# Sharing a stream of weight loads between two issuing engines in an eight-core decoder step

## The chip, the cores and the metric

The program runs on the 8 cores of one Trainium2 chip, one launch, with no exchange between cores. The metric is device microseconds of the slowest core, the median of several executions. All times, unless marked otherwise, are of that kind or of one profiled execution on its slowest core.

## What is computed

One decoder layer is applied to a prompt of 256 tokens and to 8 samples of 8 tokens each, in fp32, with shared weights. D_MODEL is 2048, D_FF 5632, D_IN about 10 thousand columns.

```python
z = rmsnorm(x, g_attn) @ w_in                    # GLA q,k,v,gate; FoX q,k,v,forget; two branch gates
o_gla = gated linear attention (4 heads)         # chunked recurrence, state per head
o_fox = forgetting attention (8 heads)           # prompt: causal; samples: paged past + themselves
merged = sigmoid(gate_a) * (o_gla @ w_pa) + sigmoid(gate_b) * (o_fox @ w_pb)
x = x + merged @ w_o
h = rmsnorm(x, g_ffn)
y = rmsnorm(x + (silu(h @ w_gate) * (h @ w_up)) @ w_down, g_final)
```

It also returns the new keys, values, log forget values and GLA states.

## The kernel before, in words

Each core owns 32 prompt tokens and one sample of 8 tokens, 40 columns of work in all, and reads every weight matrix once from HBM. So weights are what moves: they are cut on the host into **units** of 128 partitions x 1024 floats, 512 KB each, contiguous in HBM. `plan()` writes out by hand the order of the units, `PLAN`, 488 of them (numbered 0 to 487): first key tiles and blocks of the input projection (`w_key`, `w_gq`, `w_fox`, `w_gla`, `w_gates`), then `w_pa`, `w_pb`, `w_out`, and then for each of 11 blocks of the FFN 16 units of `w_gate_up` and 8 of `w_down`.

Every unit `u` goes into one of `RAW` = 16 buffers, `raw[:, u % 16, :]`. TensorE (PE) takes the units strictly in order: `multiply(u)` waits until `landed[u % 16]` has counted the unit's DMA, multiplies, and raises `units_done` by one. A buffer is free again when the unit that lay in it has been multiplied, so the load of unit `u` waits for `units_done >= u - 15`.

All 488 loads are issued in order by SyncE (SP) in one loop, `load(u)`, behind the four pieces of the transposed input `xT` (L403) and the narrow weights (L404). The load itself is L400. SP does nothing else until the results are stored.

The other engines walk the same list of steps `u = 0 .. UNITS + 7`. At each step a fixed set of helpers (`decays`, `tokens`, `gla`, `fox`, `jobs`, `ending`) does what is due at that step. ScalarE (ACT) has small activations: the rough reciprocal square roots at L490 and L491 (step 2), the softplus chains at L485 to L487 (steps 4 and 6), copies out of PSUM at L592 from step 12 on, the exponentials of the gates at L599, the silu of a gate block (L613), and the copies of turned activations (L627, L623). The last block of the projections frees PE's PSUM banks through these copies. Before its loop ACT issues three DMAs: `gains` (L649), `rules` (L657) and `resid` (L658). GpSimd (POOL) issues the GLA state, the paged keys and values and the smaller stores, through a DMA queue of its own (L437 to L467).

An instruction queue is served in order: what stands behind a wait on ACT waits too.

Of the kernel before, what the change touches and what calls it, by code (L numbers as in the profile page):

```python
# [56 lines left out]
RAW = 16  # L57
# [68 lines left out]
UNITS = len(PLAN)  # L126
# [94 lines left out]
def hybrid_step(nc, xT, x_tokens, page_rows, row_in_page, cache_kT, cache_v, cache_lf, state_gla, g_final, gains_in, rules_in, a2_in, w_narrow,  # L221
                w_key, w_gq, w_gla, w_fox, w_gates, w_pa, w_pb, w_out, w_gate_up, w_down, y_out, kT, v_prompt, v_sample, lfT, state_s, state_p):
    def source(u):
        kind, n, i = PLAN[u]
        if kind == "down":
            return w_down[8 * n + i]
        if kind == "key":
            return w_key[2 * n + i] if n < GH else w_fox[2 * (n - GH) + i]
        if kind == "gv":
            return w_gla[8 * n + i]  # L230
        if kind == "fv":
            return w_fox[2 * FH + 8 * n + i]
        if n < J_FQ:
            return w_gq[i]
        if n < J_R:
            return w_fox[2 * FH + 16 + 8 * (n - J_FQ) + i]
        if n < J_GATE_A:
            return w_gla[16 + 8 * (n - J_R) + i]
        if n < J_PA:
            return w_gates[8 * (n - J_GATE_A) + i]  # L240
        if n < J_PB:
            return w_pa[4 * (n - J_PA) + i]
        if n < J_OUT:
            return w_pb[4 * (n - J_PB) + i]
        if n < J_FFN:
            return w_out[8 * (n - J_OUT) + i]
        return w_gate_up[8 * (n - J_FFN) + i]

    with ExitStack() as ctx:
        def sb(name, shape, dt=F32):  # L250
            return ctx.enter_context(nc.sbuf_tensor(name, shape, dt))
# [4 lines left out]
        raw = sb("weights_raw", [P, RAW, WIDTH])  # L256
# [107 lines left out]
        def bank(b, a=0, n=512, rows=P):  # L364
            return psum[0:rows, b, a:a + n]

        def bank3(b, a, m, n, rows=P):
            return psum[0:rows, b, a:a + m * n].rearrange("p (m n) -> p m n", m=m)
# [20 lines left out]
        on = {name: ctx.enter_context(nc.semaphore(name)) for name in SIGNALS}  # L389
        landed = [ctx.enter_context(nc.semaphore(f"weights_landed_{s}")) for s in range(RAW)]  # L390
# [3 lines left out]
        @block.sync  # L394
        def _(sp):
            def load(u):

                if u >= RAW:
                    sp.wait_ge(on["units_done"], u - RAW + 1)
                sp.dma_start(raw[:, u % RAW, :], source(u)).then_inc(landed[u % RAW], 16)  # L400

            for c in range(4):
                sp.dma_start(x_raw[:, 4 * c:4 * c + 4, :], xT[:, 4 * c:4 * c + 4, :]).then_inc(on[f"x_landed_{c}"], 16)  # L403
            sp.dma_start(narrow_w, w_narrow).then_inc(on["narrow_landed"], 16)  # L404
            for u in range(UNITS):
                load(u)
            sp.wait_ge(on["y_ready_first"], 1)
            sp.dma_start(y_out[:, 0:2, :], final[:, 0:2, :]).then_inc(on["y_stored"], 16)
            sp.wait_ge(on["y_stored"], 32)
# [65 lines left out]
        def _(act):  # L475
            steps = [0]

            def link(instruction):
                steps[0] += 1
                instruction.then_inc(on["scalar_steps"], 1)  # L480
                act.wait_ge(on["scalar_steps"], steps[0])

            def softplus_minus(e, z):

                link(act.activation(e, z, ACT.Abs))  # L485
                link(act.activation(e, e, ACT.Exp, scale=-1.0))
                return act.activation(e, e, ACT.Ln, bias=1.0)  # L487

            def rough_rstd(out, mean, name):
                link(act.activation(out, mean, ACT.Ln))  # L490
                act.activation(out, out, ACT.Exp, scale=-0.5).then_inc(on[name], 1)  # L491

            def decays(u):
                if u == AT_SUM + 1:
                    act.wait_ge(on["x_mean_ready"], 1)
                    rough_rstd(rstd_x[:, :], mean_x, "x_rstd_rough")
                if u == AT_JOIN + 1:
                    act.wait_ge(on["narrow_ready"], 1)
                    softplus_minus(e_f, z_f).then_inc(on["lf_exp_ready"], 1)
                if u == AT_ZA + 1:  # L500

                    act.wait_ge(on["za_done"], 1)
                    softplus_minus(e_la[:, 0:2, :], psum[:, 5:7, :])
                    softplus_minus(e_la[0:NT, 2, :], bank(7, 0, 512, NT)).then_inc(on["la_exp_ready"], 1)
                if u == AT_SUMS + 1:
                    act.wait_ge(on["sums_done"], 1)
                    of_prompt = psum[:, 5:7, :].rearrange("p b (h t) -> p (b h) t", h=2)
                    of_samples = bank3(MORE, SEQ, GH, 2 * NT)
                    of_sample, to_end_s = of_samples[:, :, 0:NT], of_samples[:, :, NT:2 * NT]
                    act.activation(k_dec[:, :, NT:T], of_prompt, ACT.Exp, scale=1.0 / 16)  # L510
                    act.activation(k_dec[:, :, 0:NT], of_sample, ACT.Exp, scale=1.0 / 16)
                    act.activation(decay_q[:, :, NT:MINE], of_prompt[:, :, 0:OWN], ACT.Exp, scale=-1.0 / 16)
                    act.activation(decay_q[:, :, 0:NT], of_sample, ACT.Exp, scale=-1.0 / 16)
                    act.activation(k_end[:, :], bank(MORE, 0, SEQ, ZDK), ACT.Exp, scale=1.0 / 16)
                    act.activation(k_end_s[:, :, :], to_end_s, ACT.Exp, scale=1.0 / 16)
                    at = SEQ + 2 * GH * NT
                    act.activation(lf_tok[:, 0:2, :], bank3(MORE, at, 2, FH), ACT.Copy)
                    act.activation(lf_tok[0:NT, 2, :], bank(MORE, at + 2 * FH, FH, NT), ACT.Copy).then_inc(on["decays_ready"], 1)

            def tokens(u):  # L520
                for b in range(0, 8, 2):
                    if u == AT_TOK + b + 1:
                        act.wait_ge(on["x_turned"], b + 1)
                        act.wait_ge(on["tok_rstd_ready"], 1)
                        s, c = b // 4, b % 4
                        act.activation(x_tok[:, s, 512 * c:512 * c + 512], bank(5 + b % 2), ACT.Copy, scale=rstd_tok[:, s:s + 1]
                                       ).then_inc(on["x_tok_act"], 1)
                    for n, (first, width) in enumerate(((AT_Y, MIX), (AT_Y_FOX, SEQ))):
                        if u == first + b + 1:
                            act.wait_ge(on["y_done"], 8 * n + b + 1)  # L530
                            act.activation(y[:, 2 * b:2 * b + 2, 0:width], bank3(5 + b % 2, 0, 2, width), ACT.Copy
                                           ).then_inc(on["y_ready_act"], 1)
# [99 lines left out]
            def ending(u):  # L632
                for m in range(NBLOCK):
                    if u == DOWN_END[m] + 1:
                        act.wait_ge(on["y_scaled"], m + 1)
                        squared = act.activation(squares[:, m, :], resid[:, m, :], ACT.Square, accum_out=sums_sq[:, 1, m:m + 1])  # L636
                    if m == 0 and u == DOWN_END[0] - 1:
                        act.preload_act_table_set("natural_log_exp_and_others")
                    if u == DOWN_END[m] + 1 and m == NBLOCK - 1:
                        squared.then_inc(on["y_squared"], 1)  # L640
                        act.wait_ge(on["y_mean_ready"], 1)
                        rough_rstd(rms[:, 1, 1:2], rms[:, 1, 0:1], "y_rstd_rough")
                        act.wait_ge(on["y_rstd_ready"], 1)
                        act.activation(final[:, 2:4, :], final[:, 2:4, :], ACT.Copy, scale=rms[:, 1, 1:2]).then_inc(on["y_ready_rest"], 1)  # L644
                        act.wait_ge(on["y_ready_rest"], 1)
                        act.dma_start(y_out[:, 2:4, :], final[:, 2:4, :]).then_inc(on["y_stored"], 16)
# [4 lines left out]
            for c in range(4):  # L651
# [4 lines left out]
                if c == 2:  # L656
# [2 lines left out]
                act.activation(squares_x[c], x_raw[:, 4 * c:4 * c + 4, :].rearrange("p k t -> p (k t)"), ACT.Square  # L659
                               ).then_inc(on["x_squared"], 1)  # L660
            for u in range(UNITS + AFTER):
                decays(u)
                tokens(u)
                gla(u)
                for g in range(GROUPS):
                    fox(u, g)
                jobs(u)
                ending(u)
# [798 lines left out]
```

## Time and profile before

| what | value |
|---|---|
| median of 3 runs | 821.02 us (819.55 to 821.43) |
| the profiled execution, its own time | 821.37 us |
| its span on the slowest core (core 2), first to last instruction | 819.0 us |
| spans of the 8 cores | 816.9 to 819.0 us |
| PE busy | 667.4 us, 81% |
| ACT busy | 60.4 us, 7% |
| HBM traffic of one core | 263.06 MB read, 1.34 MB written |

The profile is read so: "PE" rows are matmuls, "PEld" weight loads into the array, "SPq", "ACTq" and "POOLq" are DMA instructions that those engines issue, with the time for which the issuing instruction stands in its queue. "Us to landing" runs from the issue to the last of 16 signals of the transfer. "DMA" is the mean busy share of the core's 16 DMA engines, GB/s what they moved.

### The profile page before, as it was taken

The page shows a single profiled execution, that of the slowest core. Times are in us where ns is not written, and L with a number is a line of the kernel's source. Part 1 is how long each engine was busy: PE and PEld are TensorE (multiplying, and loading weights), DVE is VectorE, ACT ScalarE, POOL GpSimd, SP SyncE. Part 2 cuts the span into 40 slices and gives each one's busy share as a digit, 9 for nine tenths or more (in the row PEclk, how much of TensorE's full clock was granted, in tenths as well). Part 3 has the DMA queues.
Part 4 walks back from the last instruction along what each step waited for, and adds up shares of the span by engine and source line. Part 5 has one row for each costly group of instructions (what it writes and reads, how often), then busy time and mean ns, then how long its engine had stood idle before and what let it go on. Part 6 is the DMA issues. An engine that isn't in the chain of part 4 may idle for free.

```text
span 819.0 us, 11031 instructions; the slowest of 8 cores (816.9 to 819.0 us)
## 1 busy us (share of the span) xinstructions
PE 667.4 (81%) x4969; PEld 338.1 (41%) x4969; DVE 84.8 (10%) x187; ACT 60.4 (7%) x145; POOL 15.2 (2%) x29
## 2 busy tenths in 40 slices
PE   4999999999999999988878766666666666676665
PEld 3756765576676655532323222222222222222221
DVE  4213121121302200100000000000000000000002
ACT  4131010000100101000100000000000000000001
POOL 2200000000000000000000000000000000000000
PEclk9999999999999998888878999999999999999999
DMA  8999999999999999999999999999999999999994
GB/s 263 330 338 325 337 320 316 302 324 331 338 324 341 324 332 329 333 331 327 336 321 346 317 343 330 335 344 316 345 319 339 322 336 328 338 340 323 336 324 152
DMA packets 73021, 265.14 MB, mean 324 GB/s; under 512 B 8462, under 2 KB 8462, under 8 KB 72847
## 3 DMA queue, kind: packets, MB, share of 16 engines
q1 hardware_dynamic: 71109, 258.52, 95.6%
q0 software_dynamic: 1344, 4.01, 1.4%
q10 hardware_dynamic: 522, 1.91, 0.7%
q8 instruction: 39, 0.64, 0.3%
q14 instruction: 7, 0.06, 0.0%
HBM read 263.06 MB, written 1.34 MB: 323 GB/s over the span
## 4 chain that ended last, share of the span: by engine, by line
DMA 59%; PE 37%; SPq 3%; issue 0%; ACT 0%; DVE 0%; DVEq 0%
PE banks L955 36%; DMA weights_raw<-in_w_gate_up 26%; DMA weights_raw<-in_w_down 25%; DMA weights_raw<-in_w_out 5%; DMA weights_raw<-in_w_fox 3%; SPq L400 3%; PE banks L958 1%; SPq L403 0%; ACT y L644 0%; ACT y L636 0%; SPq L404 0%; DVE resid L907 0%; ACT rms L491 0%; ACT rms L490 0%; DVE rms L915 0%
## 5 line engine op out<-in xcount | busy, mean ns | idle before, releaser
L955 PE MATMUL banks<-weights_raw,area 128*40 128x256 f32 x2368 | 329.1, 404 | 131.9 <-DMA weights_raw<-in_w_gate_up 84.8
L955 PEld LDWEIGHTS banks<-weights_raw,area 128*40 128x40 f32 x2368 | 125.5, 120 | 329.9 <-DMA weights_raw<-in_w_gate_up 168.8
L955 PE MATMUL banks<-weights_raw,x_in 128*40 128x256 f32 (+2 forms) x1024 | 132.5, 432 | 1.2 <-DMA weights_raw<-in_w_fox 1.2
L955 PE MATMUL banks<-x_in,weights_raw 128*128 128x264 f32 x384 | 92.8, 401 | 10.5 <-DMA weights_raw<-in_w_key 10.5
L955 PEld LDWEIGHTS banks<-x_in,weights_raw 128*128 128x128 f32 x384 | 74.4, 197 | 27.6 <-DMA weights_raw<-in_w_key 11.2
L955 PEld LDWEIGHTS banks<-weights_raw,x_in 128*40 128x40 f32 (+2 forms) x1024 | 55.2, 116 | 45.1 <-issue 10.2
L857 DVE SCALAR_TENSOR_TENSOR y<-banks,rms,y 104x256 f32<-104x256 f32 x11 | 5.3, 483 | 385.7 <-PE banks L955 385.7
L955 PE MATMUL banks<-weights_raw,y 128*32 128x128 f32 (+2 forms) x416 | 30.7, 329 | 0.0
L955 PEld LDWEIGHTS banks<-weights_raw,y 128*32 128x32 f32 (+1 forms) x416 | 16.6, 117 | 21.4 <-issue 17.4
L613 ACT ACTIVATE y<-banks,rms 104x256 f32<-104x256 f32 x11 | 5.2, 474 | 213.0 <-PE banks L955 213.0
L955 PE MATMUL banks<-weights_raw,fox_in 128*40 128x256 f32 x128 | 17.6, 438 | 0.0
L955 PE MATMUL banks<-weights_raw,gla_in 128*40 128x256 f32 x128 | 17.5, 413 | 0.0
L627 ACT ACTIVATE area<-banks 128x160 f32<-128x160 f32 x11 | 3.3, 304 | 171.7 <-PE banks L958 171.7
L955 PE MATMUL banks<-probs_t,x_tok 128*128 128x256 f32 x64 | 16.0, 392 | 0.0
L864 DVE RECIPROCAL gates<-exps 104x256 f32<-104x256 f32 x8 | 14.0, 1753 | 0.3
L955 PEld LDWEIGHTS banks<-probs_t,x_tok 128*128 128x128 f32 x64 | 11.5, 189 | 4.5 <-issue 3.2
L955 PE MATMUL banks<-mix,x_tok 128*128 128x192 f32 x64 | 12.5, 339 | 0.0
L955 PEld LDWEIGHTS banks<-weights_raw,fox_in 128*40 128x40 f32 x128 | 8.6, 132 | 7.6 <-issue 0.5
L955 PEld LDWEIGHTS banks<-mix,x_tok 128*128 128x128 f32 x64 | 10.2, 189 | 3.2 <-issue 3.2
L955 PEld LDWEIGHTS banks<-weights_raw,gla_in 128*40 128x40 f32 x128 | 7.4, 123 | 8.0 <-issue 3.3
L599 ACT ACTIVATE exps<-banks,rstd_tok 104x256 f32<-104x256 f32 x8 | 3.8, 474 | 80.7 <-PE banks L955 80.7
L740 DVE TENSOR_TENSOR fox_k<-banks,rstd_x 128x264 f32<-128x264 f32 x8 | 3.5, 432 | 57.5 <-PE banks L955 57.5
(220 smaller groups left out, 216.9 us busy)
## 6 DMA issues: line engine op xcount, KB each, us to landing
weights_raw<-in_w_gate_up SPq DMA_DIRECT2D x176, 512.0 KB, 19.1
weights_raw<-in_w_down SPq DMA_DIRECT2D x88, 512.0 KB, 19.1
weights_raw<-in_w_gates SPq DMA_DIRECT2D x64, 512.0 KB, 13.4
weights_raw<-in_w_fox SPq DMA_DIRECT2D x48, 512.0 KB, 14.9
weights_raw<-in_w_gla SPq DMA_DIRECT2D x32, 512.0 KB, 14.4
weights_raw<-in_w_out SPq DMA_DIRECT2D x32, 512.0 KB, 18.7
weights_raw<-in_w_pa SPq DMA_DIRECT2D x16, 512.0 KB, 11.9
weights_raw<-in_w_pb SPq DMA_DIRECT2D x16, 512.0 KB, 10.1
```

Of the source, the lines that this page charges most:

```text
L400: sp.dma_start(raw[:, u % RAW, :], source(u)).then_inc(landed[u % RAW], 16)
L599: act.activation(exps[0:PAIR, j % 2, :], result, ACT.Exp, scale=rstd_tok[0:PAIR, 5:6]).then_inc(on["block_copied"], 1)
L613: act.activation(silu_g[:, 0, :], result, ACT.Silu, scale=rms[:, 0, 1:2]).then_inc(on["block_copied"], 1)
L627: act.activation(hidden[b % 2][:, :, :], turned(), ACT.Copy).then_inc(on["turned_copied"], 1)
L740: dve.tensor_tensor(out, bank(n if n < 2 else 0, 0, T), rstd_x[:, :], ALU.mult).then_inc(on["key_read"], 1)
L857: dve.scalar_tensor_tensor(out=hidden_tok[:, b % 2, :], in0=result, scalar=rms[:, 0, 1:2], in1=silu_g[:, 0, :], op0=ALU.mult, op1=ALU.mult ...
L864: dve.reciprocal(gates[:, j - J_GATE_A, :], e).then_inc(on["gate_ready"], 1)
L955: return pe.matmul(out, lhsT, rhs, start=start, stop=stop, skip_group_check=True)
L958: return pe.transpose(out, in_, ident[0:rows, 0:rows])
```

## The change

Units 0 to 15 stay with SP, as do all even units behind them. The odd units 17, 19, ... 487, 236 of 488, are issued by ACT. ACT issues unit `u + 15` as the first thing of its step `u`, for even `u` from 2 to 472, behind the wait `units_done >= u`. Buffers, sizes, the order in which PE takes the units, and all arithmetic stay.

```diff
@@ -403,7 +403,8 @@
             for u in range(UNITS):
-                load(u)
+                if u < RAW or u % 2 == 0:
+                    load(u)
@@ -479,6 +480,11 @@
+            def load(u):
+
+                act.wait_ge(on["units_done"], u - RAW + 1)
+                act.dma_start(raw[:, u % RAW, :], source(u)).then_inc(landed[u % RAW], 16)
...
@@ -659,6 +665,8 @@
             for u in range(UNITS + AFTER):
+                if u % 2 == 0 and u + RAW - 1 < UNITS and u > 0:
+                    load(u + RAW - 1)
                 decays(u)
                 tokens(u)
                 gla(u)
```

How it moves instructions is seen on ACT at the start of its loop of steps. `y`, `x_tok` and `rstd_x` are the tiles of the norm and the decays. Before:

```order
L659 ACTIVATE x_tok<-area 128x1056
L490 ACTIVATE rstd_x<-y 128x264 [waits x_mean_ready]
L491 ACTIVATE rstd_x<-rstd_x 128x264 [waits scalar_steps]
L485 ACTIVATE y<-y 8x264 [waits narrow_ready]
L486 ACTIVATE y<-y 8x264 [waits scalar_steps]
L487 ACTIVATE y<-y 8x264 [waits scalar_steps]
L485 ACTIVATE x_tok<-banks 128x1024 [waits za_done]
```

The same place after the change (L487 is now the load):

```order
L665 ACTIVATE x_tok<-area 128x1056
L487 DMA weights_raw<-in_w_fox 128x1024 [waits units_done]
L496 ACTIVATE rstd_x<-y 128x264 [waits x_mean_ready]
L497 ACTIVATE rstd_x<-rstd_x 128x264 [waits scalar_steps]
L487 DMA weights_raw<-in_w_fox 128x1024 [waits units_done]
L491 ACTIVATE y<-y 8x264 [waits narrow_ready]
L492 ACTIVATE y<-y 8x264 [waits scalar_steps]
L493 ACTIVATE y<-y 8x264 [waits scalar_steps]
L487 DMA weights_raw<-in_w_fox 128x1024 [waits units_done]
L491 ACTIVATE x_tok<-banks 128x1024 [waits za_done]
```

Three loads, of units 17, 19 and 21, now stand ahead of the activations of steps 2, 4 and 6.

In the FFN, late in ACT's list, each block's silu (L613 before) and copy (L627 before) have loads around them. After the change:

```order
L487 DMA weights_raw<-in_w_gate_up 128x1024 [waits units_done] x3
L487 DMA weights_raw<-in_w_down 128x1024 [waits units_done] x4
L619 ACTIVATE y<-banks,rms 104x256 [waits block_taken,units_done]
L487 DMA weights_raw<-in_w_gate_up 128x1024 [waits units_done] x5
L633 ACTIVATE area<-banks 128x160 [waits block_turned]
```

Before, nothing stood between these activations; now 12 loads pass per block of 24 units.

## Rows read from the trace of the kernel before

**Rows 1.** The page: busy shares in 40 slices, and the DMA queues.
```profile
PE   4999999999999999988878766666666666676665
...
DMA  8999999999999999999999999999999999999994
...
q1 hardware_dynamic: 71109, 258.52, 95.6%
```

**Rows 2.** Busy time by stretch, core 2: PE, PEld, DVE, ACT, POOL, PEclk, DMA share, GB/s.
```profile
20.00:51.00 31.00, 29.77 (x197) 18.67 (x197) 6.30 (x14) 7.37 (x12) 5.60 (x7) 0.94 1.01 332
51.00:100.00 49.00, 49.00 (x338) 32.98 (x336) 10.03 (x27) 5.56 (x16) 0.00 (x0) 1.00 0.99 331
100.00:123.00 23.00, 23.00 (x160) 15.37 (x158) 4.63 (x11) 3.35 (x8) 0.00 (x0) 1.00 0.97 320
123.00:143.00 20.00, 20.00 (x169) 10.39 (x166) 3.87 (x8) 1.40 (x3) 0.61 (x1) 1.00 0.98 316
143.00:173.00 30.00, 30.00 (x247) 18.67 (x245) 6.49 (x15) 3.34 (x10) 0.67 (x1) 0.94 0.97 316
173.00:343.00 170.00, 170.00 (x1434) 105.34 (x1430) 30.42 (x56) 13.13 (x37) 2.79 (x6) 0.95 1.00 329
343.00:811.00 468.00, 336.13 (x2416) 130.04 (x2416) 12.51 (x32) 15.72 (x42) 0.00 (x0) 0.95 0.99 329
```

**Rows 3.** The chain that ended last, in order of time: start us, us, what.
```profile
24.08 26.73 DMA weights_raw<-in_w_fox
50.80 0.04 issue
50.85 6.71 PE banks L955 x36
...
338.89 4.34 PE banks L955 x32
...
343.63 18.87 DMA weights_raw<-in_w_out
...
793.34 17.38 DMA weights_raw<-in_w_down
810.72 0.04 issue
810.77 1.09 PE banks L955 x8
```

**Rows 4.** Timeline of PE, 15 to 60 us: start us, us, what, count.
```profile
24.07 3.83 PE L955 MATMUL banks<-x_in,weights_raw 128*128 128x264 f32 x16
27.73 0.61 PE L955 MATMUL banks<-y,ones 128*128 128x264 f32 x2
28.18 7.28 PE L955 MATMUL banks<-x_in,weights_raw 128*128 128x264 f32 x32
36.44 2.10 PE L955 MATMUL banks<-weights_raw,x_in 128*40 128x256 f32 x15
41.56 7.06 PE L955 MATMUL banks<-weights_raw,x_in 128*40 128x256 f32 x48
50.85 1.06 PE L955 MATMUL banks<-weights_raw,x_in 128*40 128x256 f32 x8 [0.96 <-DMA weights_raw<-in_w_fox]
```

**Rows 5.** DMA issues by tile, whole span: KB each, median us to landing.
```profile
weights_raw<-in_w_gate_up SPq DMA_DIRECT2D x176, 512.0 KB, 19.1
weights_raw<-in_w_gq SPq DMA_DIRECT2D x8, 512.0 KB, 27.6
area<-in_state_gla POOLq DMA_DIRECT2D x1, 512.0 KB, 8.4
```

**Rows 6.** DMA queues in the stretch 20 to 51 us: packets, MB, share.
```profile
q1 hardware_dynamic: 2001, 7.29, 72.0%
q0 software_dynamic: 816, 2.63, 25.0%
```

**Rows 7.** DMA issues in the stretch 123 to 173 us.
```profile
weights_raw<-in_w_gates SPq DMA_DIRECT2D x20, 512.0 KB, 11.4
weights_raw<-in_w_gla SPq DMA_DIRECT2D x8, 512.0 KB, 7.9
```

**Rows 8.** Source line L400: duration of the issue in ns, min/median/max; landing.
```profile
L400 SPq DMA_DIRECT2D weights_raw<-in_w_gate_up x176: 442/1304/4281, 373.1 to 768.2; - x176
L400 SPq DMA_DIRECT2D weights_raw<-in_w_gates x64: 327/328/1377, 90.4 to 246.1; - x64
...
DMA to landing us min/median/max: 4.4/18.7/33.2
```

**Rows 9.** Timeline of ACT, 0 to 45 us.
```profile
9.44 0.34 ACTq L657 DMA_DIRECT2D rules<-in_rules  x1
9.82 1.33 ACTq L658 DMA_DIRECT2D resid<-in_x_tokens  x1
28.90 0.42 ACT L490 ACTIVATE rstd_x<-y 128x264 f32<-128x264 f32 x1 [13.63 <-DVEq L687]
41.66 1.02 ACT L485 ACTIVATE x_tok<-banks 128x1024 f32<-128x1024 f32 x1 [2.53 <-PE banks L955]
44.77 0.57 ACT L485 ACTIVATE x_tok<-banks 8x512 f32<-8x512 f32 x1
```

## The prediction

> **What bounds the kernel now.** I read the page first. DMA is at 9 tenths or more in all slices but the first and the last, while PE falls from 9 to 6 tenths behind the middle; nearly all of the traffic is on one queue, q1, SP's [rows 1]. Then the busy time by stretch, where the reader should compare the columns PE and DMA share [rows 2]. From 51 to 343 us PE is busy in every microsecond. From 343 to 811 us it is busy 336 of 468 us, and the DMA engines are at 0.99 with 329 GB/s. Third, the chain that ended last [rows 3] says the same in order: up to 50.80 us it hangs on the landing of a weight unit, from 50.85 to about 343 us it is PE without a break, and from 343.63 to 810.72 us it is landings again, each followed by one short piece of PE. It ends with the last unit and 1.09 us of PE.
>
> So the end is set by when the DMA engines have moved everything. They are late for two reasons only: their rate, and the moments at which they had nothing to do. The second is visible: from 100 to 173 us the share is 0.97, 0.98 and 0.97 [rows 2], which makes 23 x 0.03 + 20 x 0.02 + 30 x 0.03 = 2.0 us idle. There SP waits for PE to free a buffer: of 16 buffers most hold landed units that PE has not reached. **In that stretch the DMA engines already depend on how far PE has come.** This matters below.
>
> **What the change moves.** No byte, no multiplication and no buffer is added. 236 issues of 512 KB leave SP for ACT. Their price on SP is 0.33 us where the queue has room, and 1.30 us at the median in the FFN, where the issue stands until there is room [rows 8].
>
> *Issue time on ACT.* 236 x 0.33 us = 78 us for the cheap form; ACT is busy 60 of 819 us, and the loads are spread one per two units. In the critical start ACT's first activation at 28.90 us [rows 9] would be put off by one issue, 0.33 to 1.33 us (the two prices of an ACT issue in the same rows). It stands behind `units_done >= 2`, which is reached at 27.9 us, where unit 1 ends [rows 4], and the activation was waiting for a later signal anyway. PE has units 2 and 3 to multiply until 35.5 us [rows 4] before it needs the result. I cost this at nothing; without that cover it would be one issue, at most 1.33 us. In the FFN the silu and the copy of a block are used a block later, 8 to 16 units of slack, so nothing there either.
>
> *Wait on ACT.* ACT now waits for `units_done >= u` at every even step. What ACT does at step u waits for PE's work of step u - 1 or later in any case, so little is put behind a wait that it did not have. Zero.
>
> *Order of landing.* This is the large term. With one queue units land in the order in which PE takes them. With two, the engines share their time between the queues. The trace shows that: in 20 to 51 us SP's queue got 72.0% and POOL's 25.0% of the DMA time [rows 6], and the GLA state, 512 KB on POOL's queue, landed 8.4 us after its issue while units on SP's long queue took 27.6 us at the median [rows 5]. So an odd unit issued by ACT overtakes the SP units that stand in line. The Trainium skill, "DMA: Bandwidth & Descriptors", section "Queues, rings and completion order", has it that each DMA engine goes round robin between its queue rows packet by packet; by that rule ACT's queue would have half of the time whenever it holds something, and the trace (8.4 against 27.6 us) agrees in kind.
>
> Count the overtakers. Unit 13 is the one that ends the DMA part of the start, at 50.80 us [rows 3]; all units up to 15 are SP's. ACT issues unit 17 at 27.9 us (units 0, 1 done), 19 at 35.5 (2, 3 done), 21 at 38.5 (4, 5), 23 at about 45 (behind the softplus activations that begin at 41.66 and 44.77 us), 25 at about 46.5, 27 at about 50 [rows 4, 9]. With 8.4 us to landing, the first five are through before a unit 13 that comes some 8 us later; the sixth would be half through, and I leave it to the range. Each costs 0.524 MB / 332 GB/s = 1.58 us of the engines [rows 2]. 5 x 1.58 = 7.9 us: PE starts unit 13 at about 58.7 instead of 50.85 us. Bounds: 0 if the queues did not share, 6 x 1.58 = 9.5 us.
>
> *How much of it reaches the end.* From there PE is the chain, with no idle time up to 343 us, so it carries all of the 7.9 us, and every buffer from then on comes free 7.9 us later. The DMA engines have moved no fewer bytes by 58 us, only other ones. They lose time where the buffers run out. In 123 to 173 us loads land 7.9 us (w_gla) to 11.4 us (w_gates) after issue, where the shortest landing anywhere is 4.4 us [rows 7, 8]. With buffers 7.9 us later, a load can be shorter by 7.9 - 4.4 = 3.5 us at best, so at least 4.4 us is lost; at most all 7.9. I take 6.5, near the upper end, since the share is already below 1 for 73 us [rows 2]: the slack is used up. Behind 173 us the share is 1.00 and 0.99: what was lost is not made good, because nothing there is idle.
>
> *The end.* Units 486 (SP) and 487 (ACT) now share the engines and land nearly together, where one followed the other. PE then has two pieces of 1.09 us [rows 3] behind the last landing in place of one: 0 to 1.1 us, I take 0.5.
>
> **Sum.** Against the profiled execution: 821.4 + 6.5 + 0.5 = 828.4 us. The median of the runs shown is 0.35 us below that execution (821.02 and 821.37), so I predict 828.0 us. The forecast's own range is 821.0 + 4.4 to 821.0 + 9.5 + 1.1, so 825.4 to 831.6 us.
>
> **Rivals.**
>
> *Faster: the second queue keeps the engines better fed.* SP's issue stands 1.30 us in the FFN against 0.33 us elsewhere [rows 8], as if its queue were full; two queues may hold all 16 units. For it: the share in 343 to 811 us is 0.99, not 1, and the rate 329 GB/s, where the first stretch had 332 with three queues at work [rows 2]. Against it: at most 1% of 468 us, 4.7 us, can come from share; the 19.1 us to landing [rows 5] is a deep line already. It decides once the rate behind 343 us rises by more than 7.0 / 468 = 1.5%, to 334 GB/s; at 337 GB/s (2.4%, 11.4 us) the time is 821.0 + 7.0 - 11.4 = 816.6 us. Chance 17%.
>
> *No change: the order of landing does not matter.* If ACT's units do not overtake, or the buffers absorb the shift, only the end is left: 821.0 + 0.5 = 821.5 us. For it: bytes and rate are the same, and the DMA share is high everywhere. Against it: [rows 5, 6]. Chance 13%. The Trainium skill, in the same page under "Issuing engines are not separate DMA queues", says that DMAs issued by several engines interleave on the same 16 DMA engines and that this saves only the sequencer's issue time. By that rule alone the sum would be zero, since SP's issue time is hidden here.
>
> *Slower still: the two queues share one limit.* If what makes SP's issue stand for up to 4.28 us [rows 8] also holds ACT, ACT stands in its loads for most of the FFN and of the output projection, and its four copies of the merged block come late. PE would wait there up to 4.3 us once, outside the cover of the buffers: 828.0 + 4.3 = 832.3 us. For it: ACT's second issue at 9.82 us took 1.33 us, its first 0.34 [rows 9]. Against it: in the stretch where PE is the chain SP's issues take 0.33 us, so no queue is full there. Chance 8%.
>
> **How the numbers follow.** Forecast 62%, with the third rival 70% slower by more than 0.2%, 1.6 us, which is about what a measurement of this kernel can tell from no change; 13% within it; 17% faster. The range that should hold the time 8 times in 10 is 818.5 to 834.0 us: it takes in the no-change case and the slower rival, and leaves out most of the faster one.
>
> **What would show it.** Right: the PE row of unit 13 starts at 57 to 60 us with idle time put down to landings from 45 us on; odd units from 17 land 5 to 9 us after their issue, well before 13; the DMA share in 100 to 173 us falls from 0.97 to about 0.9; the rate behind 343 us stays at 329 GB/s; the last two units land within 1 us. Wrong: unit 13 starts by 52 us (no overtaking), or the share in 100 to 173 us stays (the shift is absorbed), or the rate behind 343 us differs by 1% or more (two queues change what a packet costs). ACT's issues above 1 us would point to the shared limit.

## The result and the profile after

The changed kernel took 833.2 us (median of 4 runs, 832.49 to 833.67) where the kernel before took 821.0 us (median of 3) on the same chip: 1.0143 times, 95% interval 1.0127 to 1.0160, so 12 us slower. In some executions, whatever the kernel, the cores of one die or of both show a lower granted clock and the time is some per cent longer; all medians, ratios and intervals here leave those out. The profiled execution took 832.49 us, its slowest core is core 5 with a span of 830.7 us (core 2: 830.3 us).

The page of the changed kernel, shares in 40 slices and DMA queues:

```profile
PE   3979999999999999777766667666666666676665
...
DMA  8999998999999999999999999999999999999993
GB/s 250 323 343 323 305 283 278 300 337 319 335 326 329 331 331 332 324 338 323 336 326 334 331 321 343 322 340 329 331 330 325 337 325 336 323 338 325 335 327 124
...
q1 hardware_dynamic: 37125, 134.77, 49.3%
q10 hardware_dynamic: 34506, 125.65, 46.2%
```

The weights now come through two queues, q1 (SP) and q10 (ACT), which answer to the one q1 of [rows 1]. The third line (GB/s) has a dip in slices 5 to 8, about 83 to 166 us; apart from the first and the last slice, the rate falls nowhere else.

Busy time by stretch, changed kernel, core 2, the same core and columns as [rows 2]:

```profile
20.00:51.00 31.00, 27.57 (x179) 17.42 (x177) 6.30 (x14) 6.98 (x11) 5.88 (x7) 0.94 1.00 327
51.00:100.00 49.00, 45.73 (x288) 28.75 (x285) 7.32 (x20) 5.57 (x15) 0.00 (x0) 0.90 0.96 308
100.00:123.00 23.00, 23.00 (x166) 15.64 (x165) 4.28 (x11) 2.82 (x7) 0.00 (x0) 1.00 0.94 308
123.00:143.00 20.00, 20.00 (x176) 10.26 (x180) 5.44 (x11) 1.21 (x3) 0.00 (x0) 1.00 0.83 243
143.00:173.00 30.00, 30.00 (x268) 18.02 (x261) 4.71 (x7) 3.35 (x8) 0.61 (x1) 1.00 1.00 314
173.00:343.00 170.00, 165.44 (x1424) 105.46 (x1424) 32.94 (x65) 13.94 (x41) 3.46 (x7) 1.00 1.00 329
343.00:811.00 468.00, 292.30 (x2392) 136.72 (x2390) 10.82 (x28) 14.46 (x37) 0.00 (x0) 0.99 1.00 331
```

Read the last two columns against [rows 2]. What was not moved in a stretch, in us at 329 GB/s, is the difference in GB/s times the length: 51 to 100 us (331 - 308) x 49 / 329 = 3.4; 100 to 123 us 0.8; 123 to 143 us (316 - 243) x 20 / 329 = 4.4; 143 to 173 us 0.2. Together 8.8 us, all before 173 us. Counted in bytes from the start of the span, core 2 has moved 51.84 MB by 173 us where it had moved 54.96 MB before: 3.12 MB, 9.5 us at 329 GB/s. In the mean of the eight cores it is 51.91 against 55.13 MB, 9.8 us. From 173 to 343 us the rate is that of before; for what lies behind, see experiment 5.

PE around unit 13, changed kernel, core 2, timeline:

```profile
41.68 4.03 PE L963 MATMUL banks<-weights_raw,x_in 128*40 128x256 f32 x24
46.85 1.06 PE L963 MATMUL banks<-weights_raw,x_in 128*40 128x256 f32 x8 [1.14 <-DMA weights_raw<-in_w_gq]
50.21 1.14 PE L963 MATMUL banks<-weights_raw,x_in 128*40 128x256 f32 x8 [2.29 <-DMA weights_raw<-in_w_gq]
53.47 1.94 PE L963 MATMUL banks<-weights_raw,x_in 128*40 128x256 f32 x8 [2.12 <-DMA weights_raw<-in_w_gq]
56.55 3.64 PE L963 MATMUL banks<-weights_raw,x_in 128*40 128x256 f32 x16 [1.14 <-DMA weights_raw<-in_w_fox]
60.12 2.13 PE L963 MATMUL banks<-rules,la 128*128 128x256 f32 x6
```

Where PE ran through 48 matmuls in one piece in [rows 4] and then waited 0.21 and 0.96 us for the last two units, it now waits for four landings in a row, 6.7 us in all. The decay products (`rules,la`), which follow unit 13, start at 60.12 us; in the kernel before they start at 51.84 us. PE enters the stretch without idle time 8.3 us late (in the mean of the eight cores 60.38 against 51.53 us, 8.85 us). PE's next piece of other work, before and then changed, core 2 of both:

```profile
57.42 0.29 PE L958 MATMUL banks<-rules,lf_rows 8*128 8x8 f32 x3
66.26 0.29 PE L966 MATMUL banks<-rules,lf_rows 8*128 8x8 f32 x3
```

By there it is 8.84 us, since the 28 matmuls of the decay products took 6.3 us in place of 5.7, and it is still 8.84 us at 160 us of the kernel before (the product `area,q_dec`, 160.23 against 169.07 us).

The end of the chain, changed kernel, core 2, the core of [rows 3], and its last row on core 5:

```profile
821.20 0.04 issue
821.25 1.95 PE banks L963 x16
```

```profile
820.39 3.01 PE banks L963 x24
```

On core 2 the landing that PE last waited for is 821.20 - 810.72 = 10.5 us later, and behind it stand two units, 1.95 us, in place of one of 1.09: 10.48 + 0.86 = 11.3 us, which is the growth of the core's span (819.0 to 830.3 us). On core 5 PE's last piece starts at 820.39 where it started at 809.84 us, 10.5 us later, and has three units, 3.01 us. In the mean of the eight cores it is 10.4 us for the landing and 1.3 us for the end; four cores have two units there and four have three.

### The profile page after: what moved, and what is told of

It is laid out like the page before. It is cut to its first block, busy times and chain, and to the rows that moved or that the text cites. A ratio compares the mean times of both kernels' runs of the same rounds, so it can differ in the third digit from the quotient of the medians.

```text
span 830.7 us, 11031 instructions; the slowest of 8 cores (827.7 to 830.7 us)
## 1 busy us (share of the span) xinstructions
PE 652.2 (79%) x4969; PEld 331.2 (40%) x4969; DVE 84.9 (10%) x187; ACT 60.4 (7%) x145; POOL 15.2 (2%) x29
## 3 DMA queue, kind: packets, MB, share of 16 engines
q10 hardware_dynamic: 34506, 125.65, 46.2%
## 4 chain that ended last, share of the span: by engine, by line
DMA 60%; PE 36%; SPq 2%; issue 0%; ACT 0%; DVE 0%; DVEq 0%
PE banks L963 35%; DMA weights_raw<-in_w_gate_up 32%; DMA weights_raw<-in_w_down 18%; DMA weights_raw<-in_w_out 6%; DMA weights_raw<-in_w_fox 5%; SPq L400 2%; PE banks L966 1%; SPq L403 0%; SPq L404 0%; ACT y L650 0%; ACT y L642 0%; DVE resid L915 0%; ACT rms L496 0%; ACT rms L497 0%; DVE rms L690 0%
## 5 line engine op out<-in xcount | busy, mean ns | idle before, releaser
L963 PE MATMUL banks<-weights_raw,area 128*40 128x256 f32 x2368 | 316.7, 390 | 148.4 <-DMA weights_raw<-in_w_gate_up 93.9
L963 PEld LDWEIGHTS banks<-weights_raw,area 128*40 128x40 f32 x2368 | 121.3, 117 | 339.0 <-DMA weights_raw<-in_w_gate_up 176.7
L963 PE MATMUL banks<-weights_raw,x_in 128*40 128x256 f32 (+2 forms) x1024 | 134.5, 433 | 5.2 <-DMA weights_raw<-in_w_gq 5.1
L963 PE MATMUL banks<-x_in,weights_raw 128*128 128x264 f32 x384 | 92.9, 401 | 11.7 <-DMA weights_raw<-in_w_key 11.7
## 6 DMA issues: line engine op xcount, KB each, us to landing
weights_raw<-in_w_gate_up SPq DMA_DIRECT2D x88, 512.0 KB, 24.4
weights_raw<-in_w_gate_up ACTq DMA_DIRECT2D x88, 512.0 KB, 24.3
weights_raw<-in_w_down SPq DMA_DIRECT2D x44, 512.0 KB, 24.3
weights_raw<-in_w_down ACTq DMA_DIRECT2D x44, 512.0 KB, 24.6
```

What stands on the lines that cost most here:

```text
L963: return pe.matmul(out, lhsT, rhs, start=start, stop=stop, skip_group_check=True)
```

## Experiments

Ratios are to the kernel before, on the chip of each run (the median of the kernel before was 824.0, 824.0 and 837.2 us on the three chips), with 95% intervals. "Above" is the ratio less 1, times that median. A time beside it is the median of the run itself, so the two can differ by some tenths. Experiments 1, 2, 4, 5, 7 and 8 edit the changed kernel, 3 and 6 the kernel before. On no chip of the experiments was the kernel before profiled; where the start of PE is compared on one chip, experiment 1 (chip of 1, 2, 3 and of 6 with 44) or 5 (chip of 4, 5, the first of 8 and of 6 with 34) stands for it, since both leave the start as it was.

**Theory A**: odd units overtake SP's line at the start; PE enters its busy stretch late; buffers come free late, and the DMA engines stand idle for as long. **Rivals**: two queues cost time by themselves (B); ACT's waits and issues hold PE up (C).

**1. Odd units on ACT only from 193 on.**

```diff
-                if u < RAW or u % 2 == 0:
+                if u < 193 or u % 2 == 0:
...
-                if u % 2 == 0 and u + RAW - 1 < UNITS and u > 0:
+                if u % 2 == 0 and 193 <= u + RAW - 1 < UNITS:
```

> ACT issues only the odd units from 193 on (buffers freed behind about 305 us); all before stay with SP. Theory A (six odd units overtake unit 13 at the start, PE starts the compute-bound stretch 8.8 us late, and the DMA engines run out of buffers between 80 and 143 us): none of that happens, so 821 + 1 us for the shared landing of the last two units, 821 to 823 us, and PE's first row with idle time at 50.8 us as before. Rival B (two queues cost time by themselves, all along the run): two thirds of the run still has two queues, so about 821 + 8 = 829 us. Rival C (ACT's silu and copies behind the loads hold PE up in the FFN): near 833 us.

Measured 828.95 us, 1.0056 (1.0042 to 1.0069), 4.6 us above. The start is as before (on core 6, the slowest, PE's decay products at 51.94 us, DMA share 0.99 in 123 to 143 us), but the expected 1 us was 4.6. DMA issues in 343 to 811 us, to landing, and then PE's end, core 6:

```profile
weights_raw<-in_w_gate_up SPq DMA_DIRECT2D x88, 512.0 KB, 24.4
weights_raw<-in_w_gate_up ACTq DMA_DIRECT2D x88, 512.0 KB, 12.7
```

```profile
808.14 1.93 PE L963 MATMUL banks<-weights_raw,area 128*40 128x256 f32 x16 [1.01 <-DMA weights_raw<-in_w_down]
811.55 8.83 PE L963 MATMUL banks<-weights_raw,area 128*40 128x256 f32 x80 [1.48 <-DMA weights_raw<-in_w_down]
```

ACT's units land 12 us earlier than SP's to the very end: they met a line of SP's when they began, overtook it, and kept the lead. So when SP's late unit lands, the odd ones have long been there, and PE has ten units to do, 8.83 us, behind the last landing it waits for (six to ten on the eight cores). These 7.7 us more at the end do not show in full, since the landing ahead of them, at 811.5 us, is only 0.8 us later than that of [rows 3], on a chip on which the kernel before takes 3 us more. My expectation had missed this; the idea that entering beside a full line costs stands, the price of 1 us for the end does not. The same line for the changed kernel has 24.4 and 24.3 us: there the two queues had evened out.

**2. Only the first six odd units on ACT.**

```diff
+                if u < RAW or u % 2 == 0 or u > 27:
...
+                if u % 2 == 0 and 0 < u <= 12:
```

> ACT issues only units 17, 19, 21, 23, 25, 27; SP issues all others, so after 60 us there is one queue. Theory A: nearly the whole loss stands, 821 + 8.8 (shift of PE) to 12 less 1 for the end = 830 to 832 us; unit 13 starts at 57 to 58 us and the DMA share in 123 to 143 us is 0.85 or less. Rival B (two queues cost time all along): 821 + 0.5 = 821.5 us.

Measured 1.0117 (1.0100 to 1.0133), 9.6 us above (833.9 us). Busy time by stretch, its slowest core, 2:

```profile
51.00:100.00 49.00, 44.89 (x278) 27.06 (x279) 7.32 (x20) 5.57 (x15) 0.00 (x0) 0.86 0.93 294
100.00:123.00 23.00, 23.00 (x161) 16.41 (x161) 4.07 (x11) 2.11 (x5) 0.00 (x0) 1.00 0.95 313
123.00:143.00 20.00, 20.00 (x166) 11.03 (x166) 5.65 (x12) 1.93 (x5) 0.00 (x0) 1.00 0.76 232
```

Six of 488 loads, 2.5% of what the change moves, give most of its loss: 9.6 us, where the change itself costs 12 us on the first chip and 9.3 on another (experiment 7). B and C are out as main causes.

**3. PE late, one queue.** The kernel before, with matmuls on constants ahead of unit 13.

```diff
+                if u == 13:
+                    for _ in range(23):
+                        add(bank(TURN, 256, 256), ones[:, 0:P], ones[:, 0:SEQ], start=True, stop=True)
```

> The kernel before, with one queue, and 23 matmuls of 128x256 on constants ahead of unit 13 on PE (0.38 us each, 8.8 us), whose result nothing reads. It has the late PE without the overtaking. If the second step of theory A holds (a PE that is 8.8 us late in a stretch without idle time makes the DMA engines run out of buffers), the DMA share in 123 to 143 us falls to about 0.85 and the time is 821 + 7 to 9 = 828 to 830 us. If 16 buffers absorb it, 821 to 824 us. If the loss in the changed kernel has to do with odd units holding buffers, this one loses clearly less than e2_six.

Measured 1.0125 (1.0108 to 1.0142), 10.3 us above (834.6 us). On its slowest core, 6, the added matmuls and the stretch:

```profile
49.98 10.20 PE L955 MATMUL banks<-ones 128*128 128x256 f32 x46
60.11 1.06 PE L955 MATMUL banks<-weights_raw,x_in 128*40 128x256 f32 x8
```

```profile
123.00:143.00 20.00, 20.00 (x169) 10.72 (x167) 5.44 (x11) 1.93 (x5) 0.00 (x0) 1.00 0.80 231
```

PE's decay products start at 61.10 us, 9.3 us later than in [rows 4] (in the mean of the eight cores 61.18 us, 9.1 later than in experiment 1), and the time grows by 10.3 us, more than the 7 to 9 expected. No transfer was reordered, PE's granted clock stayed at 1.00 in 51 to 100 us, and on every core one unit stands behind the last landing. So the second step of A holds by itself: **the whole of the delay passes**, and neither a second queue nor a slower PE is needed for it.

**4. Three overtakers instead of six.**

```diff
+                if u < RAW or u % 2 == 0 or u > 21:
...
+                if u % 2 == 0 and 0 < u <= 6:
```

> ACT issues only units 17, 19 and 21. Dose for the first step of theory A: three overtakers of 1.58 us shift unit 13 by 4.7 us, to 55.5 us, and the end by the same, 4 to 5 us above the kernel before (half of what six cost, 9.6 us). If the loss has a threshold (16 buffers absorb the first few us), it is under 2 us.

Measured 1.0061 (1.0039 to 1.0082), 5.0 us above (829.3 us). Its core 5 has the decay products at 56.82 us, 5.0 us later than core 5 of the kernel before (51.81 us). Three cost half of six: no threshold is seen. In the mean of the eight cores, and against the run of the same chip that leaves the start as it was, PE is 8.6 us late in experiment 2, 9.1 in 3 and 4.7 in 4, for 9.6, 10.3 and 5.0 us of time.

**5. From unit 29 on.**

```diff
+                if u < 29 or u % 2 == 0:
...
+                if u % 2 == 0 and 29 <= u + RAW - 1 < UNITS:
```

> ACT issues the odd units from 29 on, so none overtakes before unit 13; unit 13 starts at 50.8 us as before. But SP's line is some ten units deep when ACT begins at about 59 us, and PE has only 2 to 3 us of landed units in hand there. Theory A: PE then stalls in 60 to 80 us for about 3 us, and odd units keep landing some 10 us earlier than even ones to the end, where PE has several landed units left behind the last even one: 3 to 6 us above the kernel before. If only the start matters: 0 to 1 us.

Measured 1.0075 (1.0053 to 1.0098), 6.2 us above (830.4 us), where 3 to 6 were expected. Unit 13 is on time (decay products at 51.61 us on core 5). On core 5 PE is busy 46.25 of 49 us in 51 to 100 us, so the stall that was expected is there, 2.8 us. The uneven lines that were expected to last did not: in 343 to 811 us SP's `w_gate_up` loads land in 24.6 us and ACT's in 24.5 (core 5).

What makes up the rest of the 6.2 us was not measured apart, but two parts can be read. Behind the last landing stand two or three units in place of one, 0.9 us or more. And the rate is a little lower. In 380 to 780 us, FFN in every kernel, the engines of a core moved, in the mean of the eight cores, 132.8 MB in the kernel before and 132.2 MB in the changed one; on the chip of experiment 1, 132.2 MB with one queue there (2 and 3) and 131.8 with two (1); on the chip of experiment 5, 132.1 MB with one (4) and 131.8 with two (5). That is 0.2 to 0.5% less with two queues, 0.9 to 2.2 us over the 468 us behind 343 us. So B has a small part, though each figure is of a single profiled execution.

**6. POOL's loads late, one queue.** POOL's state and paged loads wait for 44 or 34 units.

```diff
             pool.wait_ge(on["narrow_done"], 1)
+            pool.wait_ge(on["units_done"], 44)
```

> The kernel before, with the same mechanism used the other way: POOL's 512 KB state and four paged loads, which overtake SP's units on POOL's queue between 25 and 45 us, are issued only when 44 units are done (about 117 us). Theory A: unit 13 starts up to 4 units earlier, 44 to 50 us, PE runs ahead by that, the idle time of the DMA engines between 100 and 173 us (2.0 us) goes and the loads fill what is left: 821 - 2 = 819 us, at best 818. If the order of landing at the start does not matter: 821 us. If POOL's loads come too late for PE's step at about 160 us: over 823 us.

> The kernel before, with POOL's state and paged loads issued when 34 units are done (about 95 us), where e4_pool_late waited for 44. In e4_pool_late PE was no earlier at unit 13 (it is busy without a break from 28 to 48 us in any case), and the engines stood idle between 80 and 117 us with POOL's 2.6 MB still to come. With the loads ahead of that idle time they should fill it: the DMA share stays at 0.99 from 51 to 173 us, and the time is 0 to 2 us below the kernel before. If moving them at all costs the same, it is 2 us above.

Measured 1.0028 (1.0018 to 1.0038) for 44, 2.3 us above, and 0.9999 (0.9986 to 1.0012) for 34: no difference. The first missed by its sign. Busy time by stretch with 44, core 0:

```profile
51.00:100.00 49.00, 49.00 (x339) 33.07 (x336) 9.67 (x25) 5.59 (x15) 0.00 (x0) 1.00 0.98 311
100.00:123.00 23.00, 23.00 (x158) 15.28 (x157) 4.99 (x12) 3.32 (x8) 5.07 (x6) 1.00 0.86 277
```

and PE with 34, core 5 of its run:

```profile
40.34 7.11 PE L956 MATMUL banks<-weights_raw,x_in 128*40 128x256 f32 x64
47.38 5.72 PE L956 MATMUL banks<-rules,la 128*128 128x256 f32 x28
```

PE now runs through to unit 13 without a wait, but gains only what its idle time was, not 4 units: the decay products start at 49.39 us in the mean of the eight cores against 52.23 in experiment 5, 2.8 us earlier, and the waits before unit 13 on core 5 of experiment 5 were 2.8 us. With 44, the buffers are full and the engines idle (0.86) while POOL's bytes are still to come. Bytes taken out of the start have to be back before the engines run dry. With 34 they are, the share stays at 1.00 in 100 to 173 us (core 5), and yet the time is the same. The interval has room for a gain of 1.2 us at most, so the 2.0 us that core 2 had idle before did not come back. Why is open: that a late PE costs its whole delay does not mean that an early one gains it.

**7. The change with POOL's loads at 34 units, and the change again beside it.** The edit is the change and the wait of experiment 6 with 34.

> The changed kernel, with POOL's state and paged loads issued when 34 units are done. These loads, 5 units' worth, otherwise land before unit 13 too. Theory A: with them out of the way the overtakers take their place, unit 13 starts at 50 to 53 us, and the 12 us of the change shrink to 1 to 4 us above the kernel before. If the loss were due to two queues or to ACT's waits, it stays at 10 to 12 us.

> The changed kernel itself, on the same chip as the two beside it, so that e11_after_pool_34 is compared with it and not only with the kernel before: 1.0143 times the kernel before, as measured at first, 835 to 837 us where the kernel before takes 824.

Measured 1.0011 (0.9997 to 1.0024), 0.9 us above, and for the change itself 1.0111 (1.0089 to 1.0133), 9.3 us above, below the 1.0143 that was expected; this chip was slower in all kernels (837.2 us before), and PE's part of the bound is larger on it: in 173 to 343 us the granted clock was 0.89 in the change (core 0) and 0.92 with POOL's loads late (core 6), with a DMA share of 0.89 and 0.95. PE around unit 13, first the change, then with POOL's loads late, core 0 of both:

```profile
56.01 1.06 PE L963 MATMUL banks<-weights_raw,x_in 128*40 128x256 f32 x8 [1.71 <-DMA weights_raw<-in_w_fox]
59.44 1.93 PE L963 MATMUL banks<-weights_raw,x_in 128*40 128x256 f32 x8 [2.37 <-DMA weights_raw<-in_w_fox]
61.30 2.91 PE L963 MATMUL banks<-rules,la 128*128 128x256 f32 x6
```

```profile
45.41 7.11 PE L964 MATMUL banks<-weights_raw,x_in 128*40 128x256 f32 x64
52.45 5.72 PE L964 MATMUL banks<-rules,la 128*128 128x256 f32 x28
```

All 236 loads are still on ACT, with all its waits, and some 8 of 9 us are gone. In the mean of the eight cores the decay products start at 51.67 us in place of 59.06: the overtakers take the place that POOL's loads had. It is no faster than the kernel before, so no version here beats that.

**8. Two queues from the first unit on, twice.** SP has only even units. ACT issues 1, 3, ... 15 at the head of its loop of steps; in the second version 1 and 3 at about 8 us and 5 to 15 at the head of the loop.

```diff
+                if u == 0:
+                    for n in range(1, RAW, 2):
+                        load(n)
```

```diff
+                if c == 1:
+                    load(1)
+                    load(3)
...
+                if u == 0:
+                    for n in range(5, RAW, 2):
+                        load(n)
```

> Two queues from the first unit on: ACT issues 1, 3, ... 15 at the head of its loop (about 15 us), and all odd units behind them as in the change; SP has only even units. Neither queue has a line that the other overtakes. Theory A (all of the loss is the overtaking of SP's line at the start, plus the end): unit 13 starts at 50 to 52 us, the DMA share in 123 to 143 us stays near 0.98, no line is left uneven, and the time is 0 to 2 us above the kernel before. Rival B (two queues cost time by themselves): clearly more than 4 us above it.

> In e7_balanced ACT began its odd units only at 15 us, SP's even units overtook unit 1 and PE stood idle for 5.7 us before it, so that run did not have balanced queues. Here ACT issues 1 and 3 at about 8 us, between its first activations, and 5 to 15 at the head of its loop; SP has the even units. Theory A (order of landing at the start, not the number of queues, costs the time): PE has unit 1 by 24 us and unit 13 starts at 50 to 53 us, the shift at unit 13 decides: 0 to 3 us above the kernel before, that is the shift plus 1 us. Rival B (two queues cost by themselves): over 5 us above it although unit 13 is on time.

Of the first only one run of eight can be compared, 832.5 us, and so it has no ratio; the second took 1.0074 (1.0048 to 1.0101), 6.2 us above. Neither did what it was made for. Core 4 of the first, PE before unit 1, and core 1 of the second, before unit 13:

```profile
28.58 5.67 PE L967 MATMUL banks<-x_in,weights_raw 128*128 128x264 f32 x16 [5.65 <-DMA weights_raw<-in_w_key]
```

```profile
56.44 1.93 PE L970 MATMUL banks<-weights_raw,x_in 128*40 128x256 f32 x8 [3.10 <-DMA weights_raw<-in_w_fox]
```

In the first SP's even units overtook unit 1 (cores 0 to 3 wait 4.7 to 7.2 us at the same place), in the second PE still waits 3.1 us for a landing near unit 13. In the mean of the eight cores the decay products start 4.9 us later than in experiment 5 and 5.8 us later than in 7 with POOL's loads late. Expectations of 0 to 3 us were not met because PE was not on time, so these runs agree with A and do not test B.

## Why the prediction was right in kind and short in size

The forecast was 828.0 us, with a range of its own of 825.4 to 831.6 us, and the measured 833.2 us lies above it. It lies inside the wide range, 818.5 to 834.0 us, by 0.8 us, and only because the upper end of that had been set for the rival of a shared limit (832.3 us), which did not come about. That this range held is luck.

*Bound, and the stretch in which PE sets the buffers.* As predicted up to 173 us: the DMA share from 100 to 173 us fell from 0.97 to 0.93 (0.9 was said). That PE is the chain up to 343 us holds for core 2 of the kernel before with its granted clock of 0.95 in 173 to 343 us; on its core 5, at 1.00, PE has 4.7 us of idle time there, and the DMA engines are at 1.00 on both. The rate behind 343 us stayed within the 1% that the prediction allowed (132.2 against 132.8 MB in 380 to 780 us, 0.5% less).

*Order of landing.* Right. ACT's timeline in the changed kernel, core 2, up to unit 13:

```profile
27.88 0.35 ACTq L487 DMA_DIRECT2D weights_raw<-in_w_fox  x1
...
35.45 0.33 ACTq L487 DMA_DIRECT2D weights_raw<-in_w_fox  x1
...
38.67 0.34 ACTq L487 DMA_DIRECT2D weights_raw<-in_w_fox  x1
...
46.16 0.33 ACTq L487 DMA_DIRECT2D weights_raw<-in_w_key  x1
47.96 7.82 ACTq L487 DMA_DIRECT2D weights_raw<-in_w_fox  x2
```

Five are issued at 27.9, 35.5, 38.7, 46.2 and 48.0 us, within 1.5 us of the times given; the sixth only at about 55.5 us, once PE had been held up (the last row is two issues of 0.33 us and the gap between them). DMA issues in 27 to 50 us, core 2:

```profile
weights_raw<-in_w_fox SPq DMA_DIRECT2D x6, 512.0 KB, 33.7
weights_raw<-in_w_fox ACTq DMA_DIRECT2D x4, 512.0 KB, 10.0
```

ACT's loads land after 10.0 us, a little more than the 5 to 9 us that were to show the prediction right, and SP's beside them after 33.7 us. 7.9 us were predicted for PE, and it was 8.3 us on core 2 and 8.85 in the mean. The Trainium skill ("DMA: Bandwidth & Descriptors", "Queues, rings and completion order") has each DMA engine go round robin between queues. The 10.0 against 33.7 us agree with that in kind.

*How much reaches the end.* **This is the term that was mis-sized.** I took 6.5 of 7.9 us, with 4.4 as the lower bound, since a load could be 3.5 us shorter than in that stretch. The runs show that nothing is absorbed: 10.5 us on the landing that PE last waits for (core 2; 10.4 in the mean), and, with PE late by 9.3 us and one queue, 10.3 us (experiment 3). The engines were already idle at times in that stretch, and I had said so myself; a shortest landing of 4.4 us, seen elsewhere, is no slack here. Nor was 4.4 us a lower bound by its own rows: with the 11.4 us of `w_gates` in place of the 7.9 of `w_gla` the same sum leaves 0.9 us. The landing is 1.6 us later in the mean than PE was late at unit 13 (10.4 against 8.85). How this splits is open. PE's lower clock behind its waits is 0.3 to 0.6 of it, and experiment 3 has about 1 us of such excess with one queue and without that clock; the lower rate of two queues (experiment 5) would add 0.9 to 2.2.

*The end.* 0.5 us predicted, up to 1.1; it was 0.9 us on core 2 and 3.01 - 1.09 = 1.9 on core 5, 1.3 in the mean. Two units stood behind the last landing on four cores, as predicted, and three on the other four. With uneven lines it can be ten (experiment 1). In the mean of the cores the sum is 10.4 + 1.3 = 11.7 us; predicted were 7.0.

*Issue and wait on ACT.* Nothing that could be seen, as predicted. Every issue of ACT took 0.33 to 0.35 us, none stood. With both left in and the start mended the kernel is 0.9 us above the kernel before (experiment 7), at most 2 us by its interval, for ACT's part, the two queues and the end together. That holds if PE was not earlier there than in the kernel before, of which that chip has no profile.

*Rivals.* No change: ruled out. Shared limit: ruled out by ACT's issue times. Faster: more units were in flight, as its condition asks, and it brought nothing. Source line L400 in the changed kernel, and issues to landing in 343 to 811 us, core 5:

```profile
L400 SPq DMA_DIRECT2D weights_raw<-in_w_gate_up x88: 327/328/328, 379.4 to 773.0; - x88
```

```profile
weights_raw<-in_w_gate_up SPq DMA_DIRECT2D x88, 512.0 KB, 24.4
weights_raw<-in_w_gate_up ACTq DMA_DIRECT2D x88, 512.0 KB, 24.3
```

SP's issue fell from 1.30 us [rows 8] to 0.33 us, and more units are in flight, 24.4 us to landing against 19.1 [rows 5], some 15 against 12 at 329 GB/s, but the rate did not rise: they wait in a longer line. The Trainium skill, "DMA: Bandwidth & Descriptors", section "Issuing engines are not separate DMA queues", says that issuing from several engines at once saves only the time of the issue. For bandwidth this case agrees: 132.2 MB against 132.8 in 380 to 780 us. What the kernel pays is for the changed order.

## What to carry to other kernels

A second DMA queue beside a long line is a right of way: what goes on it came through in 10.0 us here while the line beside it took 33.7, whatever the order of use. Before loads are spread, count the transfers in line at the moment the second queue begins, and multiply those that overtake by the time of one. If buffers are held by an engine that is busy without a break, take a delay of that engine at full price, even where the DMA engines are what sets the end. An engine that is early need not earn anything (experiment 6).

## What was not expected of the hardware

PE's short waits slowed PE too. In 45 to 60 us the granted clock was 0.70 in the changed kernel (core 2) against 1.00 before:

```profile
45.00:60.00 15.00, 8.31 (x48) 2.80 (x44) 1.81 (x2) 2.10 (x4) 0.00 (x0) 0.70 1.01 340
```

```profile
45.00:60.00 15.00, 13.77 (x101) 8.31 (x99) 2.13 (x3) 3.77 (x12) 0.00 (x0) 1.00 1.00 338
```

The first row is of the changed kernel, the second of the kernel before. In 51 to 55 and 55 to 60 us it was 0.51 and 0.50, the lower of its two levels (1.2 GHz), behind waits of 1.14 and 2.29 us. The unit behind the wait of 2.12 us took 1.94 us instead of 1.06, and the first decay products ran slowly too: PE's delay grew there from 8.28 to 8.84 us, with PE in one piece. Experiment 3, which has no such waits, kept a clock of 1.00 in 51 to 100 us and lost 10.3 us, so this is a small part of the loss.

And a lead between two queues can last: with the odd units handed over at 193, ACT's landed in 12.7 us and SP's in 24.4 us for the rest of the run, while from 17 or 29 on both evened out.
